# Gelu of tile 0's expert groups moved to the head of the next group, and the other tiles' first U and V rows asked for earlier

**Trace summary.** The page is one execution under the profiler, slowest core; times in us unless marked ns, Lnnn a source line. Parts: engine busy times, 40 slices in busy tenths (PEclk is TensorE's granted clock), DMA queues, the critical chain, the costliest instruction groups (busy, mean ns, idle before and its releaser), DMA issues.

```text
span 1967.7 us, 18827 instructions
## 1 busy us (share of the span) xinstructions
PE 1666.2 (85%) x5944; PEld 991.4 (50%) x5944; DVE 1226.0 (62%) x3103; ACT 521.3 (26%) x1229; POOL 1040.3 (53%) x1072
## 2 busy tenths in 40 slices
PE   8999979889999997888599999777778777777876
PEld 7789857566566676556244444323233333333332
DVE  1222136686887767667766565866667666776664
ACT  2241211133565103423122222322221222212221
POOL 0000023544443444336577776677777777777773
PEclk9999989989898998988889999899998989999889
DMA  9536456987775788677799999999999999999996
GB/s 388 199 148 257 150 211 255 361 282 267 240 263 187 280 348 296 234 259 253 272 420 420 419 420 420 402 420 419 419 420 420 419 420 419 420 419 420 420 420 246
DMA packets 165843, 656.89 MB, mean 334 GB/s; under 512 B 18672, under 2 KB 18928, under 8 KB 152944
## 3 DMA queue, kind: packets, MB, share of 16 engines
q0 software_dynamic: 147456, 536.94, 70.1%
q1 hardware_dynamic: 17136, 109.31, 14.2%
q10 hardware_dynamic: 1152, 9.44, 1.3%
HBM read 653.51 MB, written 2.10 MB: 333 GB/s over the span
## 4 chain that ended last, share of the span: by engine, by line
DMA 15%; POOL 11%; PE 11%; DVE 11%; issue 5%; ACT 1%; DVEq 0%; POOLq 0%; SPq 0%; ACTq 0%
DMA V<-peer_v_dram,row_no 10%; PE bank L1171 8%; POOL U L724 6%; POOL V L724 5%; DVE U L1750 5%; DMA U<-peer_u_dram,row_no 5%; PE bank L1121 2%; DMA pw<-peer_w_dram 0%; DVE hot L1713 0%; DVE hot L1715 0%; DVE sel L1717 0%; ACT diag L1370 0%; DVE h L1770 0%; DVE hi L1686 0%; DVE sc_rest L1679 0%
## 5 line engine op out<-in xcount | busy, mean ns | idle before, releaser
L1171 PE MATMUL bank<-V,diag 128*128 128x512 f32 x1520 | 732.9, 639 | 178.9 <-DMA V<-peer_v_dram,row_no 177.0
L724 POOL DMA_INDIRECT U<-peer_u_dram,row_no x512 | 524.5, 1024 | 339.4 <-DVE dot L1750 218.8
L724 POOL DMA_INDIRECT V<-peer_v_dram,row_no x512 | 502.3, 981 | 288.2 <-DVE h L1770 141.1
L1171 PEld LDWEIGHTS bank<-V,diag 128*128 128x128 f32 x1520 | 302.9, 204 | 596.5 <-issue 355.1
L1750 DVE CUSTOM_DVE_ANT_0 U<-U,bank 128x1024 f32<-128x1024 f32 x384 | 445.6, 1216 | 143.5 <-DMA U<-peer_u_dram,row_no 143.4
L817 PE MATMUL bank<-hnT,W 128*128 128x128 f32 (+1 forms) x960 | 229.5, 399 | 6.2 <-DMA W<-w_panels_dram 5.4
L817 PEld LDWEIGHTS bank<-hnT,W 128*128 128x128 f32 x960 | 153.3, 201 | 72.7 <-issue 18.5
L1750 DVE CUSTOM_DVE_ANT_0 U<-U,hp 128x1024 f32<-128x1024 f32 x128 | 155.8, 1219 | 22.3 <-DMA U<-peer_u_dram,row_no 22.1
L1770 DVE SCALAR_TENSOR_TENSOR h<-V,wgt,h 128x1024 f32<-128x1024 f32 x128 | 163.7, 1279 | 0.3
L1417 ACT ACTIVATE gel<-dot 128x4 f32<-128x4 f32 x96 | 19.6, 205 | 499.4 <-DVE dot L1750 499.4
L729 POOL COPY row_no<-eidx 128x16 uint32<-128x16 uint32 x32 | 9.3, 290 | 255.1 <-DVE eidx L1720 255.0
(11 more groups left out here) (215 smaller groups left out, 1847.0 us busy)
## 6 DMA issues: line engine op xcount, KB each, us to landing
W<-w_panels_dram SPq DMA_DIRECT2D x84, 1024.0 KB, 7.8
pw<-peer_w_dram SPq DMA_DIRECT2D x8, 1152.0 KB, 8.3
pw<-peer_w_dram ACTq DMA_DIRECT2D x8, 1152.0 KB, 8.7
U<-peer_u_dram,row_no POOLq DMA_INDIRECT x512, 8.0
V<-peer_v_dram,row_no POOLq DMA_INDIRECT x512, 8.1
h<-x_dram SPq DMA_DIRECT2D x7, 512.0 KB, 10.0
gain<-gains_dram SPq DMA_DIRECT2D x7, 512.0 KB, 12.8
out_dram<-hp SPq DMA_DIRECT2D x4, 512.0 KB, 6.3
```

The source lines that it names most:

```text
L724: pool.indirect_dma_start(dst, None, table, bass.IndirectOffsetOnAxis(ap=row_no[:, slot, e:e + 1], axis=0)).then_inc(signal, 16)
L1171: mm = pe.matmul(bank[:, OUT1[i] + n, :], diag1[:, g % 2, j, :], V1[g % VG][:, j, n * 512:(n + 1) * 512], start=(k == 0 and j == 0), stop= ...
```

**Starting point.**

- time, median of 3 runs (lowest to highest): 1961.87 us (1961.52 to 1964.13)
- profiled execution, its own time: 1969.42 us
- its span in the profile: 1967.7 us
- busy: TensorE, VectorE, GpSimd, ScalarE: 85%, 62%, 53%, 26%
- share of the indirect (software) DMA queue: 70.1% of 16 engines, 536.94 MB
- HBM read over the span: 333 GB/s

**Computes.**

```python
def peer_ffn(hn, w_peer_q, sub_keys, peer_u, peer_v):
    q = (hn @ w_peer_q).reshape(B, S, PEER_HEADS, 2, PEER_HALF)
    sc = jnp.einsum('bshpd,hpkd->bshpk', q, sub_keys)
    ...                                     # top 16 pairs of keys: expert, gate
    def one_chunk(args):
        xc, ec, gc = args
        u = peer_u[ec]
        a = gelu(jnp.einsum('btd,bted->bte', xc, u))
        return jnp.einsum('bte,bted->btd', gc * a, peer_v[ec])
```

**Change tried.** In ScalarE's loop over tile 0's groups, Gelu of a group no longer stands in the middle of its own group but at the head of the next one, ahead of that group's other items. `V1`'s three buffers are turned by one place (`V1_0` now begins at 104.25 KB, and `V1_2` at 88.25 KB, over `V0`). On GpSimd the first six tile-1 U rows (group 0, and two of group 1) are asked for inside the tile-0 loop, at group 63 of it, ahead of the last five tile-0 rows; the two waits behind that loop are placed later among the first tile-1 rows.

```diff
-        V1 = [at(f"V1_{g}", [P, GE, D], 88.25 + 16 * g) for g in range(VG)]
+        V1 = [at(f"V1_{g}", [P, GE, D], kb) for g, kb in enumerate((104.25, 120.25, 88.25))]
...
-            for g in range(AHEAD):
-                for j in range(GE):
-                    if g == 1 and j == 2:
-
-                        pool.wait_ge(dots0_done, (ALL0 - 1) * GE0)
-                    u_row(g, j)
-            pool.wait_ge(dots0_done, ALL0 * GE0)
-            pool.wait_ge(row0_added, ALL0 * GE0)
+            picked = next((G + 2, n + 1) for G in range(ALL0) for n in range(4) if ("t1", 0) in BESIDE_DVE[G][n])
+            first_rows = [(g, j) for g in range(AHEAD) for j in range(GE)]
+
+            def rows_in_free_place(now):
+                if now == (picked[0] + picked[1] // 4, picked[1] % 4):
+                    for _ in range(GE + 2):
+                        u_row(*first_rows.pop(0))
+
+            for G in range(ALL0 + 1):
+                if G < ALL0 and G % NG0 == 0:
+                    hd = G // NG0
+
+                    at_least(pool, row0_added, (hd - 1) * TOPK)
+                    take_picks(hd, N1 + hd % 2)
+                for j in range(GE0):
+                    if G < ALL0:
+                        hd, k = divmod(G, NG0)
+
+                        rows_in_free_place((G, 2 * j))
+                        at_least(pool, dots0_done, GE0 * (G - UG0) + j + 1)
+                        gather(U0[G % UG0][:, j, :], peer_u, N1 + hd % 2, k * GE0 + j, u0_loaded[G % UG0])
+                    if G:
+                        hd, k = divmod(G - 1, NG0)
+
+                        rows_in_free_place((G, 2 * j + 1))
+                        at_least(pool, row0_added, GE0 * (G - 1 - VG0) + j + 1)
+                        gather(V0[:, (G - 1) % VG0, j, :], peer_v, N1 + hd % 2, k * GE0 + j, v0_loaded[(G - 1) % VG0])
+
+
+            for g, j in first_rows:
+                if (g, j) == (1, 2):
+
+                    pool.wait_ge(dots0_done, (ALL0 - 1) * GE0)
+                u_row(g, j)
             for g in range(NGRP):
                 for j in range(GE):
                     v_row(g, j)
+                    if (g, j) == (0, 0):
+                        pool.wait_ge(dots0_done, ALL0 * GE0)
+                    if (g, j) == (0, 2):
+
+                        pool.wait_ge(row0_added, ALL0 * GE0)
                     if g + AHEAD < NGRP:
                         u_row(g + AHEAD, j)
...
+            def gelus0(G):
+                e = G % NG0 * GE0
+                act.wait_ge(dots0_done, (G + 1) * GE0)
+                act.activation(gel[:, e:e + GE0], dot[:, e:e + GE0], ACT.Gelu).then_inc(gelu0_done, 1)
+
             for G in range(ALL0):
                 hd, k = divmod(G, NG0)
-                e = k * GE0
+                if G:
+                    gelus0(G - 1)
                 if hd + 1 < PH and k == TOPK_AT + 2:
                     soft(hd + 1)
                 beside(BESIDE[G][0])
                 beside(BESIDE[G][1])
-                act.wait_ge(dots0_done, (G + 1) * GE0)
-                act.activation(gel[:, e:e + GE0], dot[:, e:e + GE0], ACT.Gelu).then_inc(gelu0_done, 1)
                 beside(BESIDE[G][2])
...
+
+            gelus0(ALL0 - 1)
```

More of the change, by code:

```diff
@@ L730, in take_picks @@
                 stand(pool, picks_taken, q + 1)
[L733 to L749, removed]
             def u_row(g, j):
```

**After the run.** The edit hardly moved the run time (+0.39%).

The changed kernel takes 1971.55 us (median of 6 runs, 1970.52 to 1972.68), the kernel before 1963.9 us (median of 6 runs, 1961.52 to 1967.42): ratio 1.0039, 95% interval 1.0027 to 1.0051. It is slower by 7.7 us, where 3.8 us less was forecast.

A forecast was written before the change was run, and what follows sets the result against it. From about 984 us the kernel was taken as bound by fetching U and V rows, so gains had to come earlier: -3.3 us (rows) and -0.5 us (Gelu), sum -3.8 us, giving 1958.1 us, range 1953.5 to 1962.8.

The forecast's parts named there:

- The earlier rows: From 946.4 to 976.62 us, ahead of the fetch-bound stage: asking sooner cuts 4.7 us of idle or slow issue; -3.3 us.
- the term for Gelu: ScalarE's tile-0 loop: Gelu's move removes 173 us of waits for dots, though TensorE hardly waits for ScalarE; -0.5 us.
- The price: End of tile 0: VectorE's last dots slip about 6 us; two GpSimd waits may take back 1 to 2 us.
- The way to the other side: Last tile-0 dots: delayed U stalls gathering about 5 us more, Gelu holds up VectorE's weighing; 1965 us; slower 0.12.

**Why the prediction was wrong.**

The main cause: Gelu at the head of the next group puts its two table loads, beside the attention of tiles 1 to 3, where TensorE then has to wait for probabilities, and behind these waits TensorE's clock fell (0.86 in place of 1.00 over 520 to 580 us). Gelu's new place alone made the kernel 0.41% slower (8.0 us; interval 0.27 to 0.55%). The earlier rows alone made it 0.19% faster (3.7 us; interval 0.08 to 0.31%). Together the change measured 0.39% slower (1971.55 against 1963.9 us).

- **The step that failed: the term for Gelu.** The prediction gave Gelu's new place -0.5 us: it read 173.5 us in which ScalarE waited for the dots (VectorE's products with U, on which Gelu works), and took it that TensorE hardly waits for ScalarE. The waits for dots at Gelu did fall, to 85.1 us in the changed kernel. But halving them gained nothing. What decides is what stands behind Gelu in ScalarE's order. Between two exponentials one Gelu of two elements takes 2.8 us (1.28 load, 0.20 work, 1.28 load). "TensorE hardly waits for ScalarE" was a reading of a schedule in which Gelu stood elsewhere, and it can't be carried over to one in which it moves.
- **How small waits became 10 us.** From the start of group 22 to that of group 27 the changed kernel lost 10.7 us on the kernel before. Idle time of TensorE between 515 and 580 us is 2.2 us after and 0.3 us before. The rest is slow matmuls: the granted clock in 530 to 540 us is 0.58 and in 560 to 570 us 0.71, before 1.00 in every 10 us from 520 to 580. The sum of (1 - clock) over those 60 us is 8.6 us. TensorE was busy 99% of the stretch before (59.58 of 60 us), so most of this passes on to the end of the dense part, and with it to the picks of the first tile-1 head (8.3 us later).
- **That it is the attention's groups** is shown clearly one way and more weakly the other. With Gelu of groups 17 to 33 back in the middle, and everything else as changed, the kernel took 1964.43 us, 7.1 us less. With those 17 alone moved it was 0.18% slower than before (interval 0.06 to 0.31%), in runs from 1962.6 to 1971.71 us. This is less than the 0.41% for all 64; the other 47 cost some 0.16%, barely resolved.
- **That it is the table loads** is shown by copies, which load none, in place of Gelu in those 17 groups: 1960.71 us at the head and 1962.23 us in the middle. The place costs nothing without the loads, and the loads cost little without the place: with Gelu in the middle for those groups the kernel took 1964.43 us, by the ratios 1.6 us more than with the copies there.
- **What was right in the main: the earlier rows.** Forecast were -3.3 us, measured -3.7 us with Gelu left in place. The share of the DMA engines in 940 to 980 us rose from 0.76 to 0.84, and the last stage is bound by fetching in both kernels (DMA share 1.01). The price was forecast too: the last tile-0 dots slip, 8.3 us rather than 6 (VectorE idle 8.34 us for one U row), and GpSimd pays 1.4 us of it in two waits, inside the 1 to 2 us given. How near the sum came is partly luck. It took the gain from GpSimd's idle time and slow issues between the first tile-1 picks and the V row that completes their first group, 4.7 us less those waits. It counted 20 issues there, though the twentieth only starts at the end; with 19 it would be 6.0 us. And that stretch became only 1.3 us shorter (29.2 against 30.5 us). The larger part came behind it: the first V product followed the last of these issues by 5.9 us, before by 9.4 us, as the fetching had been busier ahead of it.
- **The way to the other side** named the U rows' delay and, in second place, Gelu holding up VectorE's weighing. Neither was it: VectorE waited for Gelu 3.7 us in all in the changed kernel and 3.5 us with the copies at the head, which lost no time, and the earlier rows gained.

What stays open: that the waits lower the clock is read from the traces (three executions with the longer waits, five without) and was not tried by itself. The two parts sum to +0.22%, against +0.39% measured together; the intervals (each 0.12 to 0.14% to either side) leave room for that, and whether the parts add up is not settled. Nor is it settled how much of the clock's fall is owed to the waits' length and how much to when they happened to fall; the loss in the same stretch was 7.8, 4.6 and 5.5 us in three executions with Gelu at the head. Whether the clock would have stayed high with the same waits and more other work on TensorE was not tried.

**What to carry to other kernels.**

Where an engine's order mixes two table sets, the place of the odd function can matter more than its time: find what the function's successor feeds, and put the switches where the fed engine has work queued. Read a wait by what it holds back, not by its sum: halving 173 us in which ScalarE waited for dots gained nothing, and 2 us of TensorE waiting stood beside a loss of 10. Ahead of a stage that is bound by fetching, asking for its first row 12 us earlier (945.91 in place of 957.96 us) gained 3.7 us, even though it starved an engine off the path for 8 us; time such a part apart from whatever else the change brings.

**What the hardware showed that was not expected.**

In the changed kernel TensorE, busy for 57.80 us of the 60, lost its full clock behind a single idle gap of 1.04 us, and ran the 10 us from 530 to 540 at a mean of 0.58. It did so again behind 0.77 us. Two gaps with a sum under 2 us stand beside 8.6 us of lost clock. And the gap's length alone doesn't foretell it: in another execution 13 us at half clock followed a gap of 0.39 us, and none followed one of 0.76 us.
